# Forgetting attention: walked by query tile instead of by head, the sixteen leading keys of all heads joined into one tile

## The chip, the core and the metric

The kernel runs on one core of a Trainium2 chip. A core has five engines that run side by side, each with its own in-order list of instructions, tied together by semaphores: PE (matrix products; its weight loads are listed as PEld), DVE (vector work), ACT (activation functions and copies), POOL (GpSimd) and SP (which starts DMAs). A matrix product writes into PSUM, eight banks of 512 numbers in each of 128 partitions; the other engines copy from there to SBUF. The metric is the device time of one execution in microseconds (us); lower is better.

## The reference

Three blocks are computed on 512 tokens of 1024 features in 32-bit floats: a gated delta-rule layer, a windowed attention, and a layer that mixes an mLSTM with a forgetting attention and ends with experts picked by product keys. The change lies in the forgetting attention alone. Sixteen learned tokens (`META`) are put ahead of the 512, so there are 528 keys; only the queries of the 512 tokens are needed. There are 8 heads of 64 features:

```python
logits = einsum('bhtd,bhsd->bhts', qh, kh[:, :, :end]) * scale   # qh, kh: RMS-normed
logits = logits + c[t] - c[s]            # c: running sum of log-sigmoid of a gate
logits = where(t >= s, logits, -inf)
p = softmax(logits, axis=-1)
out = einsum('bhts,bhsd->bhtd', p, vh[:, :, :end])
```

## The kernel before

The program is a chain of stages that hand their results on in SBUF. `stage_mlstm` comes ahead of the forgetting attention, and `stage_proj_turned` (tag `o2`), which multiplies the mixed features `y` with the output weights, behind it. The experts come last and take about half of the time.

`stage_forgetting_attention` works on 32 units, one for each pair of head `h` and tile `i` of 128 queries; `U` runs over the tiles inside the heads. The keys that a unit sees are the 16 leading ones and `i + 1` tiles of 128, so its `width(i)` is 144, 272, 400 or 528 columns. `S_TILES` lists the key tiles: number 0 has 16 rows, the others 128.

For each unit `u`, PE makes the scores in two halves (`scores`, L2395), 64 rows deep. DVE scales and biases them into `lg` (`logits`, L2480), adds the causal mask on the last 128 columns (`causal`, L2486), takes the row's maximum (`top`, L2490) and negates it (`shift`, L2494). ACT raises to the exponential in place and sums the row (`exp`, L2445, with a read of the accumulator). PE turns the exponentials over, key tile by key tile, into PSUM (`turn`, L2405 into bank `tp[0]`: the 16-row tile and the first two tiles; L2412 into `tp[1]`: the rest). ACT copies the first bank to `pt` (`take`, L2452 for the 16-row tile, L2453 for the others), DVE the second (L2501). PE multiplies each turned tile with the values (`mix`, L2424), `i + 2` products accumulated in bank `po[u % 2]`; DVE inverts the row's sum (L2515) and weighs the 64 finished columns into `y` (L2525).

`lg`, `pt`, the score banks and `po` are double, by the unit's parity. The order is written out by hand: PE's list goes `scores(u+3)`, `turn(u+1)`, `mix(u)` in each step; DVE's goes through the whole chain of `u+2`, then the inverse of `u`, its copy of `u+1`, and the weighing of `u`; ACT's goes `exp(u+2)`, `take(u+1)`. The logits of unit `u` wait until unit `u-2` has been turned over, since both use the same half of `lg`.

Two other pieces of work are laid between the units. `KeyScale` normalizes the keys in 8 parts of 264 columns: PE sums their squares (`sums`, L2333), ACT takes roots (L2318), and DVE inverts (L2343) and scales (L2345). The first two parts are scaled ahead of the units, the others at the units in `KEYS_AT`, since a head pair's keys are needed only when it is reached. `MlstmOut` finishes the mLSTM's output in nine DVE steps, one at every third unit from `OUT_FROM` on; five of them are 2048 columns wide, one needs a square of ACT (L2257), one a root of POOL (L2261).

Ahead of the first `turn`, PE runs `WARM` = 8 products of the identity with constants into `po` (L2431), whose results nobody reads.

## Time and profile before

| | |
|---|---|
| time, median of 3 runs | 3031.1 us (3027.63 to 3033.08) |
| span of the profiled execution | 3143.4 us; no other time of that execution is listed |
| PE busy | 2513.9 us, 80% |
| DVE busy | 1811.6 us, 58% |
| mean granted clock of PE over the span | 0.864 |
| forgetting attention, from the first key square's sum to the output projection's first row | 1506.28 to 1656.57 us of the span |

All times in the trace are counted from the span's start. The granted clock is given as a share of 2.4 GHz; in this trace it is 1.00 or 0.50 (1.2 GHz) at any moment, and a figure between is a mean over a stretch. A matrix product of 32-bit floats is two records; a transposition is one. The records of PE overlap, as a record's end takes in the way through the array, so what a step occupies is read from one start to the next start.

### The profile page before, as it was taken

The page shows a single profiled execution, that of the slowest core. Times are in us where ns is not written, and L with a number is a line of the kernel's source. Part 1 is how long each engine was busy: PE and PEld are TensorE (multiplying, and loading weights), DVE is VectorE, ACT ScalarE, POOL GpSimd, SP SyncE. Part 2 cuts the span into 40 slices and gives each one's busy share as a digit, 9 for nine tenths or more (in the row PEclk, how much of TensorE's full clock was granted, in tenths as well). Part 3 has the DMA queues.
Part 4 walks back from the last instruction along what each step waited for, and adds up shares of the span by engine and source line. Part 5 has one row for each costly group of instructions (what it writes and reads, how often), then busy time and mean ns, then how long its engine had stood idle before and what let it go on. Part 6 is the DMA issues. An engine that isn't in the chain of part 4 may idle for free. (4 is left out here: it accounts for less than half of the span.)

```text
span 3143.4 us, 31729 instructions
## 1 busy us (share of the span) xinstructions
PE 2513.9 (80%) x10649; PEld 1759.3 (56%) x10649; DVE 1811.6 (58%) x3538; ACT 976.6 (31%) x2413; POOL 1153.0 (37%) x1001
## 2 busy tenths in 40 slices
PE   6998998898999888999998799976001337999995
PEld 5667888776867777986676544432001235444442
DVE  5664333543212841613562779887877779555555
ACT  4532333223122532423322233332003777111111
POOL 0003233432422123000002266655666643555554
PEclk9999998999998989899658899988555558999998
DMA  3221000222322012221002699998999875999998
GB/s 124 81 68 41 14 14 16 81 82 68 107 70 91 1 41 68 82 81 55 4 1 87 244 363 360 328 354 323 349 375 367 333 287 192 405 402 396 397 398 316
DMA packets 215791, 586.63 MB, mean 187 GB/s; under 512 B 21968, under 2 KB 75632, under 8 KB 215376
## 3 DMA queue, kind: packets, MB, share of 16 engines
q0 software_dynamic: 110592, 402.70, 34.1%
q1 hardware_dynamic: 105040, 181.94, 16.7%
q8 instruction: 84, 1.38, 0.2%
q14 instruction: 75, 0.61, 0.1%
HBM read 582.38 MB, written 2.20 MB: 186 GB/s over the span
## 5 line engine op out<-in xcount | busy, mean ns | idle before, releaser
L2902 POOL DMA_INDIRECT expert_weights<-in_peer_u,expert_ids x384 | 371.6, 968 | 207.2 <-issue 108.1
L3187 PE MATMUL ex_lone<-expert_weights,ex_diag 128*128 128x512 f32 x512 | 246.7, 636 | 65.1 <-ACT ex_diag L3059 47.2
L2962 DVE CUSTOM_DVE_ANT_0 expert_weights<-expert_weights,ex_lone 128x1024 f32<-128x1024 f32 x244 | 282.3, 1217 | 25.2 <-issue 25.2
L3217 PE MATMUL qu_qp<-weights_raw,expert_weights 128*128 128x512 f32 x512 | 244.9, 600 | 7.4 <-DMA weights_raw<-in_peer_v 6.3
L3217 PE MATMUL qu_sp<-weights_raw,expert_weights 128*128 128x512 f32 x512 | 240.6, 592 | 0.0
L3048 ACT ACTIVATE ex_small<-expert_dots 128x1 f32<-128x1 f32 x256 | 51.1, 200 | 558.8 <-DVE expert_dots L2962 496.2
L3187 PEld LDWEIGHTS ex_lone<-expert_weights,ex_diag 128*128 128x128 f32 x512 | 102.2, 204 | 198.7 <-issue 194.8
L2902 POOL DMA_INDIRECT expert_weights<-in_peer_v,expert_ids x128 | 125.6, 981 | 138.4 <-PE ex_lone L3187 74.0
L3217 PEld LDWEIGHTS qu_qp<-weights_raw,expert_weights 128*128 128x128 f32 x512 | 92.1, 189 | 142.8 <-issue 74.9
L3217 PEld LDWEIGHTS qu_sp<-weights_raw,expert_weights 128*128 128x128 f32 x512 | 97.3, 190 | 122.5 <-issue 122.5
L2962 DVE CUSTOM_DVE_ANT_0 expert_weights<-expert_weights,ex_build 128x1024 f32<-128x1024 f32 x122 | 142.0, 1217 | 32.0 <-ACT ex_build L3112 14.2
L3210 PE MATMUL ex_build<-ex_hots 128*128 128x128 f32 x344 | 75.4, 389 | 94.1 <-ACT ex_hots L3101 54.0
L3201 PE MATMUL ex_build<-consts,expert_keys 128*128 128x128 f32 x4 | 1.4, 449 | 182.4 <-DVE expert_gates L2974 182.4
L2962 DVE CUSTOM_DVE_ANT_0 xn<-xn 128x1024 f32<-128x1024 f32 x64 | 78.5, 1226 | 98.2 <-DMA xn<-in_peer_u,expert_ids 98.1
L976 POOL TENSOR_TENSOR dc_em<-dc_dec,early_consts 128x512 f32<-128x512 f32 x8 | 11.2, 1416 | 329.6 <-ACT dc_dec L941 329.6
L3210 PEld LDWEIGHTS ex_build<-ex_hots 128*128 128x128 f32 x344 | 64.8, 281 | 104.4 <-ACT ex_hots L3101 61.4
L2902 POOL DMA_INDIRECT x_sb<-in_peer_v,expert_ids x64 | 64.7, 1012 | 126.7 <-DVE x_sb L2993 116.8
L162 PE MATMUL pd_ps<-h_t_hi,pd_w_hi 128*128 128x512 f32 x256 | 104.7, 409 | 4.3 <-DVE pd_w_lo L421 4.3
L3201 PEld LDWEIGHTS ex_build<-consts,expert_keys 128*128 128x128 f32 x4 | 0.6, 204 | 183.5 <-DVE expert_gates L2974 183.5
L164 PE MATMUL pd_ps<-h_t_hi,pd_w_lo 128*128 128x512 f32 x256 | 102.4, 400 | 0.0
L163 PE MATMUL pd_ps<-h_t_lo,pd_w_hi 128*128 128x512 f32 x256 | 101.4, 396 | 0.0
L2902 POOL DMA_INDIRECT xn<-in_peer_u,expert_ids x64 | 85.0, 1328 | 19.5 <-issue 19.5
(541 smaller groups left out, 6642.0 us busy)
## 6 DMA issues: line engine op xcount, KB each, us to landing
weights_raw<-in_peer_v SPq DMA_DIRECT2D x128, 512.0 KB
weights_raw<-in_a_w_in SPq DMA_DIRECT2D x24, 1024.0 KB
weights_raw<-in_b_w_in SPq DMA_DIRECT2D x16, 1024.0 KB
weights_raw<-in_w_in SPq DMA_DIRECT2D x14, 1024.0 KB
weights_raw<-in_peer_query SPq DMA_DIRECT2D x11, 1024.0 KB
weights_raw<-in_a_w_out SPq DMA_DIRECT2D x8, 1024.0 KB
weights_raw<-in_b_w_out SPq DMA_DIRECT2D x8, 1024.0 KB
expert_weights<-in_peer_u,expert_ids POOLq DMA_INDIRECT x384
```

What stands on the lines that cost most here:

```text
L162: nc.tensor.matmul(out, lhs[0], rhs[0], start=start, stop=False)
L163: nc.tensor.matmul(out, lhs[0], rhs[1], start=False, stop=False)
L164: return nc.tensor.matmul(out, lhs[1], rhs[0], start=False, stop=stop)
L976: nc.gpsimd.tensor_tensor(w4(em[j][:, :]), w4(dec[j][:, :]), core.e[:, C_LE:C_LE + P].unsqueeze(1).to_broadcast([P, TT, P]), ALU.mult).the ...
L2902: nc.gpsimd.indirect_dma_start(out=row, out_offset=None, in_=table, in_offset=bass.IndirectOffsetOnAxis(ap=ids[:, tile, s:s + 1], axis=0)) ...
L2962: nc.vector.tensor_tensor_reduce(u, u, row, 1.0, 0.0, ALU.mult, ALU.add, dot[:, tile % 2, s:s + 1]).then_inc(dotted, 1)
L3048: then(nc.scalar.activation(small[:, 0, at:at + 1], dot[:, tile % 2, s:s + 1], ACT.Gelu))
L3187: last = nc.tensor.matmul(acc[FIRST][half][:, :], diag[:, s % DIAGS, :], v_row(FIRST, s)[:, half * 512:(half + 1) * 512], start=False, sto ...
L3201: last = nc.tensor.transpose(build_ps[at % 2][:, n * P:(n + 1) * P], src, ident)
L3210: last = nc.tensor.matmul(build_ps[at % 2][:, t * P:(t + 1) * P], hot(g, 1)[:, t, :], hot(g, 0)[:, t, :], start=True, stop=True)
L3217: last = nc.tensor.matmul(acc[tile][half][:, :], w_t[:, k, b, :], v_block(b)[:, half * 512:(half + 1) * 512], start=False, stop=b == BLOCK ...
```

## The change

`U` now runs over the heads inside the tiles: units 0 to 7 are the eight heads of the first query tile, 8 to 15 those of the second, and so on. The parts of `KeyScale` are counted so that parts 0 to 3 are the first 264 key columns of the four head pairs and 4 to 7 the second; with `KEYS_AT` they are scaled at units 0, 2, 4, 6, 8 and 10. `OUT_FROM` goes from 5 to 7.

The 16 leading keys leave `turn`, `take` and `mix`. POOL copies the 16 exponentials of each unit into a tile `exps` of 8 heads by 16 keys (`gather`), 128 columns when a query tile is through; PE turns that once per query tile (`MetaKeys.turn`), ACT copies it (`keep`), and one product of 128 rows by 512 columns adds all heads' leading keys to the bank (`mix_meta`). Its other operand, `values`, has the leading keys' values of head `h` in rows 16 h to 16 h + 15 and columns 64 h to 64 h + 63 and zeros elsewhere; POOL, PE and DVE make it once at the start (`copy_identity`, `spread_values`, `place_values`), in the room of a tile of ones that is no longer needed.

All heads of a query tile accumulate into one bank, `po[i % 2]`, 64 columns each; only the first product of the tile has `start`. DVE inverts the eight row sums and weighs the 512 columns in one instruction per query tile (`invert`, `weigh`), behind the logits of the next tile's third unit. `tp` is double by the unit's parity, and ACT makes the whole copy of a unit's turned tiles. The constant products (`WARM`) are gone.

```diff
--- before.py
+++ after.py
@@ -2308,7 +2308,7 @@
...
-        self.part = lambda u: k_t[:, u // 2, u % 2 * HALF2:(u % 2 + 1) * HALF2]
+        self.part = lambda u: k_t[:, u % 4, u // 4 * HALF2:(u // 4 + 1) * HALF2]
...
-WARM = 8
-OUT_FROM, OUT_EVERY = 5, 3
-KEYS_AT = {1: 2, 3: 3, 8: 4, 10: 5, 16: 6, 18: 7}
+OUT_FROM, OUT_EVERY = 7, 3
+KEYS_AT = {0: 2, 2: 3, 4: 4, 6: 5, 8: 6, 10: 7}
+class MetaKeys:
...
+        self.values = core.one[:, 0:HF * DF]
...
+    def spread_values(self, pe, bank):
+        pe.wait_ge(self.copied, 1)
+        self.nc.tensor.matmul(bank[:, :], self.copies[:, :, :].rearrange("m h k -> m (h k)"), self.v[0:META, 0, :], start=True, stop=True).then_inc(self.spread, 1)
+    def place_values(self, dve, bank):
...
+        nc.vector.tensor_tensor(self.values.rearrange("p (h d) -> p h d", h=HF), bank[:, :].rearrange("p (h d) -> p h d", h=HF),
+                                self.pick[:, :].unsqueeze(2).to_broadcast([P, HF, DF]), ALU.mult).then_inc(self.placed, 1)
+    def gather(self, pool, i, h, exps):
+        self.nc.gpsimd.tensor_copy(self.exps[:, i % 2, h, :], exps).then_inc(self.gathered, 1)
+    def turn(self, pe, i, to):
+        pe.wait_ge(self.gathered, HF * (i + 1))
+        self.nc.tensor.transpose(to, self.exps[:, i % 2, :, :].rearrange("p h m -> p (h m)"), self.core.c[:, C_IDENT:C_IDENT + P]).then_inc(self.turned, 1)
+    def keep(self, act, i, turned):
+        act.wait_ge(self.turned, i + 1)
+        self.nc.scalar.activation(self.exps_t[:, :], turned, ACT.Copy).then_inc(self.kept, 1)
 def stage_forgetting_attention(nc, core, qk, v, rq, negc, y, beside):
@@ -2355,24 +2397,27 @@
...
-    U = [(h, i) for h in range(HF) for i in range(TT)]
-    nb = lambda u: sum(1 for w in range(u + 1) if U[w][1] >= 2)
+    U = [(h, i) for i in range(TT) for h in range(HF)]
+    last_of_tile = lambda u: U[u][0] == HF - 1
     with core.stage() as ctx:
         out = MlstmOut(nc, core, ctx, *beside)
+        meta = MetaKeys(nc, core, ctx, v)
...
+        meta_turned = lambda i: po[(i + 1) % 2][:, 3 * P:4 * P]
...
@@ -2380,77 +2425,91 @@
         @block.gpsimd
         def _(pool):
-            out.root(pool)
+            meta.copy_identity(pool)
+            for u, (h, i) in enumerate(U):
+                pool.wait_ge(expd, u + 1)
+                if h == 0 and i >= 2:
+                    pool.wait_ge(meta.turned, i - 1)
+                meta.gather(pool, i, h, lg[:, u % 2, 0:META])
+                if u == OUT_FROM + 5 * OUT_EVERY + 1:
+                    out.root(pool)
         @block.tensor
         def _(pe):
             def scores(u):
                 h, i = U[u]
-                if i == 0 and h % 2 == 0:
-                    pe.wait_ge(keys.scaled, h + 2)
+                if i < 2 and h % 2 == 0:
+                    pe.wait_ge(keys.scaled, 4 * i + h // 2 + 1)
...
+                if u == 1:
+                    pe.wait_ge(meta.placed, 1)
                 if u >= 2:
                     pe.wait_ge(biased, u - 1)
...
             def turn(u):
                 h, i = U[u]
                 pe.wait_ge(expd, u + 1)
-                if u:
-                    pe.wait_ge(act_taken, u)
-                for j in range(min(3, i + 2)):
-                    rows, c, _t = S_TILES[j]
-                    last = nc.tensor.transpose(tp[0][0:rows, j * P:(j + 1) * P], lg[:, u % 2, c:c + rows], ident)
-                last.then_inc(turned_a, 1)
-                if i >= 2:
-                    if nb(u) > 1:
-                        pe.wait_ge(dve_taken, nb(u) - 1)
-                    for j in range(3, i + 2):
-                        rows, c, _t = S_TILES[j]
-                        last = nc.tensor.transpose(tp[1][:, (j - 3) * P:(j - 2) * P], lg[:, u % 2, c:c + rows], ident)
-                    last.then_inc(turned_b, 1)
+                if u >= 2:
+                    pe.wait_ge(taken, u - 1)
+                for j in range(1, i + 2):
+                    _rows, c, _t = S_TILES[j]
+                    last = nc.tensor.transpose(tp[u % 2][:, (j - 1) * P:j * P], lg[:, u % 2, c:c + P], ident)
+                last.then_inc(turned, 1)
             def mix(u):
                 h, i = U[u]
-                if u >= 2:
-                    pe.wait_ge(weighted, u - 1)
-                pe.wait_ge(act_taken, u + 1)
-                if i >= 2:
-                    pe.wait_ge(dve_taken, nb(u))
-                for j in range(i + 2):
-                    rows, c, _t = S_TILES[j]
-                    last = nc.tensor.matmul(po[u % 2][:, 0:DF], pt[0:rows, u % 2, j, :], v[0:rows, j, h * DF:(h + 1) * DF], start=(j == 0), stop=(j == i + 1))
+                if h == 0 and i >= 1:
+                    pe.wait_ge(meta.kept, i)
+                if h == 0 and i >= 2:
+                    pe.wait_ge(weighted, i - 1)
+                pe.wait_ge(taken, u + 1)
+                for j in range(1, i + 2):
+                    last = nc.tensor.matmul(po[i % 2][:, h * DF:(h + 1) * DF], pt[:, u % 2, j - 1, :], v[:, j, h * DF:(h + 1) * DF],
+                                            start=(h == 0 and j == 1), stop=False, skip_group_check=True)
                 last.then_inc(mixed, 1)
+            def mix_meta(i):
+                pe.wait_ge(meta.kept, i + 1)
+                nc.tensor.matmul(po[i % 2][:, :], meta.exps_t[:, :], meta.values, start=False, stop=True, skip_group_check=True).then_inc(tiled, 1)
+            meta.spread_values(pe, sc[1][1])
             keys.sums(pe)
             for u in range(3):
                 scores(u)
             pe.wait_ge(keys.rooted, keys.N)
-            for n in range(WARM):
-                nc.tensor.matmul(po[n % 2][:, :], ident, core.e[:, C_LEVEL:C_LEVEL + 512], start=True, stop=True)
             turn(0)
             for u in range(len(U)):
                 if u + 3 < len(U):
                     scores(u + 3)
                 if u + 1 < len(U):
                     turn(u + 1)
+                    if last_of_tile(u + 1):
+                        i = U[u + 1][1]
+                        if i >= 1:
+                            pe.wait_ge(weighted, i)
+                        meta.turn(pe, i, meta_turned(i))
                 mix(u)
+                if last_of_tile(u):
+                    mix_meta(U[u][1])
         @block.scalar
         def _(act):
             def exp(u):
-                i = U[u][1]
+                h, i = U[u]
                 act.wait_ge(shifted, u + 1)
-                nc.scalar.activation(lg[:, u % 2, 0:width(i)], lg[:, u % 2, 0:width(i)], ACT.Exp, bias=col(u, 1), accum_out=col(u, 2)).then_inc(expd, 1)
+                if h == 0 and i >= 2:
+                    act.wait_ge(weighted, i - 1)
+                nc.scalar.activation(lg[:, u % 2, 0:width(i)], lg[:, u % 2, 0:width(i)], ACT.Exp, bias=col(u, 1), accum_out=total[:, i % 2, 0, h:h + 1]).then_inc(expd, 1)
             def take(u):
-                act.wait_ge(turned_a, u + 1)
+                act.wait_ge(turned, u + 1)
                 if u >= 2:
                     act.wait_ge(mixed, u - 1)
-                n = min(2, U[u][1] + 1)
-                nc.scalar.activation(pt[0:META, u % 2, 0, :], tp[0][0:META, 0:P], ACT.Copy)
-                nc.scalar.activation(pt[:, u % 2, 1:1 + n, :], tp[0][:, P:P + n * P].rearrange("p (j t) -> p j t", t=P), ACT.Copy).then_inc(act_taken, 1)
+                n = U[u][1] + 1
+                nc.scalar.activation(pt[:, u % 2, 0:n, :], tp[u % 2][:, 0:n * P].rearrange("p (j t) -> p j t", t=P), ACT.Copy).then_inc(taken, 1)
...
+                    if last_of_tile(u + 1):
+                        i = U[u + 1][1]
+                        if i:
+                            act.wait_ge(tiled, i)
+                        meta.keep(act, i, meta_turned(i))
...
@@ -2472,9 +2536,8 @@
                 hw = width(i) // 2
                 dve.wait_ge(scored, u + 1)
                 if u >= 2:
-                    dve.wait_ge(turned_a, u - 1)
-                    if nb(u - 2):
-                        dve.wait_ge(turned_b, nb(u - 2))
+                    dve.wait_ge(turned, u - 1)
+                    dve.wait_ge(meta.gathered, u - 1)
...
-            def take(u):
-                i = U[u][1]
-                if i >= 2:
-                    dve.wait_ge(turned_b, nb(u))
-                    dve.wait_ge(mixed, u - 1)
-                    nc.vector.tensor_copy(pt[:, u % 2, 3:i + 2, :], tp[1][:, 0:(i - 1) * P].rearrange("p (j t) -> p j t", t=P)).then_inc(dve_taken, 1)
+            def invert(i):
+                dve.wait_ge(expd, HF * (i + 1))
+                return own.mark(nc.vector.reciprocal(total[:, i % 2, 1, :], total[:, i % 2, 0, :]))
+            def weigh(i, inverse):
+                own.after(inverse)
+                dve.wait_ge(tiled, i + 1)
+                nc.vector.tensor_tensor(y[:, i, HM * DM:].rearrange("p (h d) -> p h d", h=HF), po[i % 2][:, :].rearrange("p (h d) -> p h d", h=HF),
+                                        total[:, i % 2, 1, :].unsqueeze(2).to_broadcast([P, HF, DF]), ALU.mult).then_inc(weighted, 1)
+            meta.place_values(dve, sc[1][1])
...
-            take(0)
             for u, (h, i) in enumerate(U):
                 if u + 2 < len(U):
                     logits(u + 2)
                     shift(u + 2, top(u + 2, causal(u + 2)))
-                dve.wait_ge(expd, u + 1)
-                inverse = own.mark(nc.vector.reciprocal(col(u, 3), col(u, 2)))
-                if u + 1 < len(U):
-                    take(u + 1)
-                own.after(inverse)
-                dve.wait_ge(mixed, u + 1)
+                if h == 0 and i >= 1:
+                    weigh(i - 1, invert(i - 1))
                 stage, at = divmod(u - OUT_FROM, OUT_EVERY)
                 if at == 0 and 0 <= stage < MlstmOut.STEPS:
                     out.advance(dve, stage)
                 if u in KEYS_AT:
                     keys.scale(dve, KEYS_AT[u])
-                nc.vector.tensor_scalar(y[:, i, HM * DM + h * DF:HM * DM + (h + 1) * DF], po[u % 2][:, 0:DF], col(u, 3), None, ALU.mult).then_inc(weighted, 1)
+            weigh(TT - 1, invert(TT - 1))
...```

PE's list at one step of the units, before (the start of the first head's second step; `fa_sc` are the scores' banks, `fa_tp` those of the turned tiles, `fa_po` those of the output, `fa_lg` the exponentials):

```order
L2395 MATMUL fa_sc<-fqk_t 128x264 x2
L2405 MATMUL fa_tp<-consts,fa_lg 16x128
L2405 MATMUL fa_tp<-consts,fa_lg 128x128 x2
L2424 MATMUL fa_po<-vf,fa_pt 128x64 x2
L2395 MATMUL fa_sc<-fqk_t 128x72 x2
L2405 MATMUL fa_tp<-consts,fa_lg 16x128
L2405 MATMUL fa_tp<-consts,fa_lg 128x128 x2
L2412 MATMUL fa_tp<-consts,fa_lg 128x128
L2424 MATMUL fa_po<-vf,fa_pt 128x64 x3
```

And now, at the last two steps of the first query tile (`mk_exps` is the gathered tile, `mk_exps_t` its turned copy, `one_sb` holds the spread values):

```order
L2449 MATMUL fa_sc<-fqk_t 128x136 x2
L2460 MATMUL fa_tp<-consts,fa_lg 128x128
L2388 MATMUL fa_po<-consts,mk_exps 128x128
L2471 MATMUL fa_po<-vf,fa_pt 128x64
L2449 MATMUL fa_sc<-fqk_t 128x136 x2
L2460 MATMUL fa_tp<-consts,fa_lg 128x128 x2
L2471 MATMUL fa_po<-vf,fa_pt 128x64
L2477 MATMUL fa_po<-one_sb,mk_exps_t 128x512
```

Each unit has lost one transposition (the 16-row one) and one product; one transposition and one wide product stand at the end of the tile.

PE's list at the start of the stage, before (`ks_sq` are the squares of the keys, `early_consts` and `consts` constants):

```order
L2333 MATMUL fa_po<-ks_sq,early_consts 128x264 x2
L2395 MATMUL fa_sc<-fqk_t 128x72 x2
L2395 MATMUL fa_sc<-fqk_t 128x136 x2
L2395 MATMUL fa_sc<-fqk_t 128x200 x2
L2431 MATMUL fa_po<-early_consts,consts 128x512 x8
L2405 MATMUL fa_tp<-consts,fa_lg 16x128
L2405 MATMUL fa_tp<-consts,fa_lg 128x128
```

And now (the first row follows directly on the sums of the query squares; `mk_copies` are eight copies of a 16 by 16 identity):

```order
L2373 MATMUL fa_sc<-vf,mk_copies 128x512
L2333 MATMUL fa_po<-ks_sq,early_consts 128x264 x2
L2333 MATMUL fa_tp<-ks_sq,early_consts 128x264
L2333 MATMUL fa_po<-ks_sq,early_consts 128x264 x2
L2333 MATMUL fa_tp<-ks_sq,early_consts 128x264
L2333 MATMUL fa_po<-ks_sq,early_consts 128x264 x2
L2449 MATMUL fa_sc<-fqk_t 128x72 x6
L2460 MATMUL fa_tp<-consts,fa_lg 128x128
```

One product has come ahead of the key sums, and the eight constant products ahead of the first transposition have gone.

DVE's list over one step with a key part, before (`ks_rt` are the roots, `fa_sm` the row's maximum and sum):

```order
L2480 SCALAR_TENSOR_TENSOR fa_lg<-fa_sc,rq,negc 128x136 x2
L2486 TENSOR_TENSOR fa_lg<-fa_lg,early_consts 128x128
L2490 TENSOR_REDUCE fa_sm<-fa_lg 128x1
L2494 TENSOR_SCALAR fa_sm<-fa_sm 128x1
L2515 RECIPROCAL fa_sm<-fa_sm 128x1
L2343 RECIPROCAL ks_rt<-ks_rt 128x264
L2345 SCALAR_TENSOR_TENSOR fqk_t<-fqk_t,ks_g,ks_rt 128x264
L2525 TENSOR_SCALAR y<-fa_po,fa_sm 128x64
```

And now, at the step in which the first query tile is weighed (`fa_total` are the eight sums):

```order
L2543 SCALAR_TENSOR_TENSOR fa_lg<-fa_sc,rq,negc 128x136 x2
L2549 TENSOR_TENSOR fa_lg<-fa_lg,early_consts 128x128
L2553 TENSOR_REDUCE fa_sm<-fa_lg 128x1
L2557 TENSOR_SCALAR fa_sm<-fa_sm 128x1
L2561 RECIPROCAL fa_total<-fa_total 128x8
L2566 TENSOR_TENSOR y<-fa_po,fa_total 128x512
L2343 RECIPROCAL ks_rt<-ks_rt 128x264
L2345 SCALAR_TENSOR_TENSOR fqk_t<-fqk_t,ks_g,ks_rt 128x264
```

The inverse, the copy and the weighing of each unit have gone from DVE's list; one inverse and one wide weighing per tile are left. The key parts, spread over heads 0 to 4 before, stand in the first eleven units.

## Rows read from the trace of the kernel before

**Rows 1.** Stretches: length, busy time of five engines, PE's clock, DMA share, GB/s.
```profile
1511.00:1527.90 16.90, 16.12 (x63) 8.93 (x61) 8.51 (x26) 6.91 (x20) 0.00 (x0) 1.00 0.00 0
1527.90:1656.30 128.40, 122.76 (x426) 93.90 (x425) 83.22 (x238) 33.34 (x119) 2.91 (x1) 0.50 0.00 1
```

**Rows 2.** PE in order of time, one head: start, us, line, names, shape, count.
```profile
1572.84 2.13 PE L2395 MATMUL fa_sc<-fqk_t 64*128 64x264 f32 x4
1574.90 0.81 PE L2405 MATMUL fa_tp<-consts,fa_lg 128*16 128x128 f32 x3
1575.64 1.30 PE L2424 MATMUL fa_po<-vf,fa_pt 16*128 16x64 f32 x4
1576.87 1.13 PE L2395 MATMUL fa_sc<-fqk_t 64*128 64x72 f32 x4
1577.93 0.81 PE L2405 MATMUL fa_tp<-consts,fa_lg 128*16 128x128 f32 x3
...
1586.62 0.59 PE L2405 MATMUL fa_tp<-consts,fa_lg 128*16 128x128 f32 x2
1587.14 2.58 PE L2424 MATMUL fa_po<-vf,fa_pt 16*128 16x64 f32 x10
1589.66 0.81 PE L2395 MATMUL fa_sc<-fqk_t 64*128 64x264 f32 x1
```

**Rows 3.** Waits from 1522.3 to 1656.3: engine, line, released by: total, times, longest.
```profile
PE fa_tp L2405 <- ACT fa_pt L2453: 5.6, 6, 1.4
```

**Rows 4.** Timeline around the key sums, the constant products and the first transposition.
```profile
1506.28 2.12 PE L2333 MATMUL fa_po<-ks_sq,early_consts 128*128 128x264 f32 x4 [0.69 <-ACT ks_sq L2322]
1515.78 7.13 PE L2431 MATMUL fa_po<-early_consts,consts 128*128 128x512 f32 x16
1516.06 0.18 ACT L2445 ACTIVATION_READ_ACCUMULATOR fa_lg<-fa_lg,fa_sm 128x1 f32 x1
1522.75 0.38 PE L2405 MATMUL fa_tp<-consts,fa_lg 128*16 128x128 f32 x2
```

**Rows 5.** PE in order of time, mLSTM stage, a wide product at the lower clock.
```profile
1473.99 2.07 PE L2185 MATMUL ml_pm<-m_row,c_sb 4*128 4x512 f32 x2
1475.99 5.34 PE L2190 MATMUL ml_ps<-mqk_t 128*16 128x512 f32 x10
```

**Rows 6.** Timeline, DVE's chain of a widest and a narrowest unit, and ACT behind each.
```profile
1561.38 0.89 DVE L2480 SCALAR_TENSOR_TENSOR fa_lg<-fa_sc,rq,negc 128x264 f32<-128x264 f32 x2
1563.55 0.73 ACT L2445 ACTIVATE fa_lg<-fa_lg,fa_sm 128x528 f32<-128x528 f32 x1 [5.46 <-DVE fa_sm L2494]
1563.88 0.48 DVE L2480 SCALAR_TENSOR_TENSOR fa_lg<-fa_sc,rq,negc 128x72 f32<-128x72 f32 x2
1565.25 0.42 ACT L2445 ACTIVATE fa_lg<-fa_lg,fa_sm 128x144 f32<-128x144 f32 x1 [0.45 <-DVE fa_sm L2494]
```

**Rows 7.** Groups of the stage by line and shape: count, busy us, mean ns, idle before.
```profile
L2343 DVE RECIPROCAL ks_rt<-ks_rt 128x264 f32<-128x264 f32 x8 | 14.4, 1802 | 8.2 <-issue 4.8 <-PE fa_po L2424 1.7 <-ACT ks_rt L2318 1.6
L2345 DVE SCALAR_TENSOR_TENSOR fqk_t<-fqk_t,ks_g,ks_rt 128x264 f32<-128x264 f32 x8 | 4.0, 494 | 0.3
L2288 DVE TENSOR_TENSOR y<-y,mo_r 128x2048 f32<-128x2048 f32 x1 | 2.3, 2293 | 2.8 <-issue 2.8
L2525 DVE TENSOR_SCALAR y<-fa_po,fa_sm 128x64 f32<-128x64 f32 x32 | 8.9, 279 | 20.3 <-PE fa_po L2424 20.2
```

**Rows 8.** Groups of POOL over the whole span: its smallest copy.
```profile
L1823 POOL COPY wa_lg<-wa_snk 128x4 f32<-128x4 f32 x32 | 6.0, 188 | 23.9 <-DVE wa_snk L1797 20.6 <-ACT wa_lg L1748 3.3
```

**Rows 9.** Timeline, POOL's one instruction of the stage and DVE beside it.
```profile
1612.20 2.91 POOL L2261 TENSOR_TENSOR mo_r<-mo_r,consts 128x16 f32<-128x16 f32 x1 [121.27 <-DVE mo_r L2285]
1613.14 0.29 DVE L2486 TENSOR_TENSOR fa_lg<-fa_lg,early_consts 128x128 f32<-128x128 f32 x1
```

**Rows 10.** Stretch inside the windowed attention, columns as in rows 1.
```profile
1070.00:1080.00 10.00, 8.73 (x74) 7.79 (x74) 8.94 (x18) 5.14 (x19) 1.72 (x4) 1.00 0.01 2
```

More of the change, by code:

```diff
@@ L2353, in stage_forgetting_attention @@
 def stage_forgetting_attention(nc, core, qk, v, rq, negc, y, beside):
     sem = lambda n: nc.alloc_semaphore(f"fa_{n}")
-    (scored, biased, step, shifted, expd, turned_a, turned_b, act_taken, dve_taken, mixed, weighted) = map(sem, (
-        "scored", "biased", "step", "shifted", "expd", "turned_a", "turned_b", "scalar_taken", "vector_taken", "mixed", "weighted"))
+    (scored, biased, step, shifted, expd, turned, taken, mixed, tiled, weighted) = map(sem, (
+        "scored", "biased", "step", "shifted", "expd", "turned", "taken", "mixed", "tiled", "weighted"))
@@ L2360, in stage_forgetting_attention @@
     ident = core.c[:, C_IDENT:C_IDENT + P]
-    U = [(h, i) for h in range(HF) for i in range(TT)]
-    nb = lambda u: sum(1 for w in range(u + 1) if U[w][1] >= 2)
+    U = [(h, i) for i in range(TT) for h in range(HF)]
+    last_of_tile = lambda u: U[u][0] == HF - 1
     with core.stage() as ctx:
         lg = sb(nc, ctx, "fa_lg", [P, 2, T2])
-        pt = sb(nc, ctx, "fa_pt", [P, 2, 5, P])
-        sm = sb(nc, ctx, "fa_sm", [P, 3, 4])
+        pt = sb(nc, ctx, "fa_pt", [P, 2, 4, P])
+        sm = sb(nc, ctx, "fa_sm", [P, 3, 2])
+        total = sb(nc, ctx, "fa_total", [P, 2, 2, HF])
```

16 lines of the change are left out of this document (added).

## The prediction

> **What bounds the kernel now.** I read the stretches of the stage first, then PE's instructions in order, then the waits, and last the timeline at both ends of the stage.
>
> The stretches [rows 1] show the forgetting attention as a PE-bound stage at PE's lower clock: from 1527.90 to 1656.30 PE is busy 122.76 of 128.40 us, DVE 93.90, ACT 83.22, POOL 2.91, and the granted clock is 0.50, that is 1.2 GHz. Ahead of it, from 1511.00 to 1527.90, it is 1.00. The DMA share is 0.00, so no transfer can hide what the stage gains or be late when it ends sooner. PE's waits inside the stage come to 5.6 us in 6 places, all for ACT's copy of the turned tiles [rows 3]. So a step taken from PE's list is paid out nearly in full, and an added one costs its whole duration.
>
> PE in order of time [rows 2] gives the prices at this clock, from start to start. Head: 1572.84 to 1589.66 = 16.82 us for four units. Scores: 1574.90 - 1572.84 = 2.06 for the widest (528 keys), 1577.93 - 1576.87 = 1.06 for the narrowest. Transpositions: three take 1575.64 - 1574.90 = 0.74, two 1587.14 - 1586.62 = 0.52, so 0.22 each and 0.08 for the start. Products: two take 1576.87 - 1575.64 = 1.23, five 1589.66 - 1587.14 = 2.52, so 0.43 each and 0.37 for the start. With one transposition and one product less, a narrowest unit takes 1.06 + 0.30 + 0.80 = 2.16 and a widest 2.06 + 0.96 + 2.09 = 5.11; by a straight line between them the two others take some 3.1 and 4.1.
>
> **The change part by part.**
>
> A. The leading keys leave each unit: four transpositions and four products fewer per head, 4 x 0.22 + 4 x 0.43 = 2.60, in eight heads **-20.8 us**, all on PE's list.
>
> B. Once per query tile one transposition (0.30 with its start) and one 128x512 product come in. The product's price has two rows. The constant products took 1522.75 - 1515.78 = 6.97 us for 16 records at the upper clock [rows 4], 0.436 per record, 0.87 per product, so 1.74 at half the clock; a 4-row product of the same 512 columns took 1475.99 - 1473.99 = 2.00 [rows 5] at the lower clock. I take 1.8, nearer to the one with 128 rows: 2.1 x 4 = **+8.4** (8.2 to 9.2).
>
> C. The start. PE now spends 1515.78 to 1522.75 on the constant products, while the first exponential with its read is through at 1516.06 + 0.18 = 1516.24 [rows 4]. The first transposition then needs only its semaphore, for which I allow 0.8 with PE's own order, so without the products it starts near 1517.05: -5.7. One wide product is put ahead of the key sums, 2.0 us; 0.69 of it lies in the idle time that PE has there [rows 4], so +1.3. Its two companions, POOL's copy of an identity and DVE's masking, are needed only by the first wide product, a whole tile later. Net **-4.4**.
>
> D. The constant products leave behind them a stretch at the upper clock, 1522.75 to 1527.90, 5.2 us [rows 1, 4]. At half the clock PE's work in it takes twice as long, but the units there are narrow and partly wait for DVE and ACT, so I count half of it: **+2.6**, between 0 and 5.2. Here the Trainium skill speaks against the change: "TensorE: Matmul & The Clock Gate", Part 1, says that the clock is throttled by default and that activity releases it, so taking away dense work ahead of a stage could hold PE at half speed in what follows. By that rule alone the sum would lose the upper clock for the whole stage; the trace has only those 5.2 us of it to lose, and they are in the term already.
>
> E. Waits inside the stage. In the first query tile all units are narrow for PE, and DVE becomes late. DVE's chain of a narrow unit takes 1565.25 - 1563.88 = 1.37 to the start of the exponential, of a widest 1563.55 - 1561.38 = 2.17 [rows 6], so some 1.6 for a second-tile unit. DVE does six narrow chains, two of the second tile and four key parts (1.80 + 0.49 = 2.30 each [rows 7]) while PE is in the first tile: 6 x 1.37 + 2 x 1.64 + 4 x 2.30 = 20.7, against PE's 8 x 2.16 = 17.3: 3.4 of wait. In the second tile two key parts, the weighing, and the first steps of the mLSTM's output, one of them up to 2.29 [rows 7], come beside units of some 3.1 on PE: 8 x 1.64 + 2 x 2.30 + 0.7 + 3 x 1.5 (my estimate for a step, between 0.7 and 2.29) = 22.9 against 24.8, with lumps that PE's two units of lead don't always cover; I allow 2. Later tiles have PE at 4 to 5 a unit, and DVE below 3. Together 5.4, in place of the 5.6 of before [rows 3], which came from ACT, and which go since `tp` is double now: **-0.2**, between -4 and +5.
>
> What is costed at nothing is hidden so. DVE's inverse, its copy of the second bank and 28 of 32 weighings leave an engine that PE does not wait for in the wide tiles, so they return nothing there. ACT takes over the second bank's copy; a 528-column exponential takes 0.73 and a 144-column one 0.42 [rows 6], so exponential and copy stay below 1.5 per unit, against 2.16 on PE. POOL's copy of 16 columns has no row in the stage: a 128x4 copy takes 0.188 [rows 8], and a 128x16 power 2.91 [rows 9]. I take 0.2, since it is a copy too. Even 2.91 leaves POOL one copy per unit, behind the exponential, with the logits of two units later waiting for it: a loop of 1.4 + 0.4 + 2.9 + 0.3 = 5.0 per two units, 2.5 each, above PE's 2.16 by 0.3 in the first tile alone, some 2 us with DVE's wait there as a cover.
>
> A second rule is weighed here. The Trainium skill's "SBUF — State Buffer", section "Who interferes with whom", has a DVE instruction with two SBUF inputs and a GpSimd instruction shut each other out of SBUF. In this trace POOL worked from 1612.20 to 1615.11, and DVE's causal mask, which has two SBUF inputs, started in it at 1613.14 and took 0.29 [rows 9]; nothing was held up. By the rule 32 copies would hold DVE for 32 x 0.19 = 6.1, of which 8 x 0.19 = 1.5 count, in the first tile; by the row none, and the sum goes by the row.
>
> F. The ends. Three units' scores lie ahead of the first transposition, where PE would wait for the first exponential anyway. Before, they were of 72, 136 and 200 columns a half, at 1.06 and, by the straight line to 264 columns, 1.4 and 1.7: 4.2; now all three are narrow, 3.2. PE does 1.0 less of its work for nothing: **+1.0**. At the end one weighing of 512 columns stands between the last product and the next stage where one of 64 columns took 0.28; it lies between 0.28 and the 2.29 of a 2048-column step [rows 7]; by their slope 0.28 + 448 x 2.01 / 1984 = 0.73, so **+0.4**.
>
> Sum: -20.8 + 8.4 - 4.4 + 2.6 - 0.2 + 1.0 + 0.4 = -13.0. The profiled execution's span is 3143.4, 112.3 above the runs' median of 3031.1; the stage has no transfer in it, so I carry the difference over unchanged: profile 3130.4, median **3018.1**. Of the terms' ends, B gives -0.2 to +0.8, D +-2.6, E -4 to +5, POOL up to 2; together, as they seldom all go one way, 3013 to 3024 for the forecast alone.
>
> **The rivals.**
>
> The clock rises in the wide tiles. The list is denser now, and the windowed attention, which has the same sequence of scores, transpositions and products, ran at 1.00 from 1070 to 1080 with PE busy 8.73 of 10.00 [rows 10]. Against it: PE was busy 96% of 128.40 us here and stayed at 0.50 [rows 1]. If it rises for the last tile, a unit is then bound by DVE, 2.17 and its share of wide steps (5 x 2.3 over 15 units, 0.77) = 2.94 in place of 5.11: 8 x 2.17 = 17.4 off, to 3000.7. Only the second half of the tile: 3009.4.
>
> The tiles' ends drain (the slower side). All heads use one bank, and a bank is free for its next tile only when its wide product is through and DVE has weighed it; the wide product itself waits for POOL's last copy, a transposition in the other bank, and ACT's copy of it. If PE finds fewer than two units queued there, it stands for the last exponential and copy (0.6), the transposition (0.3), ACT's copy (0.6), the product (1.8), the weighing behind DVE's chain (1.9 + 0.7), and the next turned tile (0.9): 6.8 per end, 3 x 6.8 = +20.4, 3038.5. It decides from the point where DVE is less than one unit ahead at units 7, 15 and 23. Against it: two banks alternate, a bank is asked for again only a tile later, and 2 x 2.16 of products stand between the last copy and its use.
>
> The gain goes elsewhere: the stage ends 13 us sooner and what comes behind starts late all the same, at 3031. For it: the experts behind take half of the time. Against: DMA share 0.00 in the stage, and the output projection's first row comes as soon as the last weighing is through.
>
> **How the numbers follow.** Forecast 0.78, the clock's rise 0.12, the gain returned 0.06, the drain 0.04. What can be told from no change here is some 0.2%, 6.1 us: below 3025 is faster. Nearly all of the forecast's own range and all of the clock's lie there; I give 0.90 to faster, 0.06 to no change, 0.04 to slower. The range has to leave out two in ten: from 3005, between the two cases of the clock, to 3026, the forecast's end with some of a partial return.
>
> **What would show it.** PE's steps in the changed profile should be 2.16 for a narrowest and 5.11 for a widest unit, the wide product 1.74 to 2.00, four of them; POOL's copies near 0.2; waits for DVE in the first query tile of 3 to 4 us and none for ACT's copies; clock 0.50 from the start of the units to the end; and the output projection 13 us earlier against the key sums' start. A granted clock of 1.00 anywhere in the last two tiles, gaps on PE at units 8, 16 and 24, or a POOL copy above 1 us would make the forecast wrong, and a later stage longer than before would show the gain returned.

## The result, and the profile after

The changed kernel takes 3000.26 us (median of 4 runs, 2997.25 to 3002.44) where the kernel before took 3029.36 beside it: ratio 0.9905, interval 0.9891 to 0.9919, that is 28.8 us off, between 24.5 and 33.0. A second set of 4 runs gave 0.9903 (0.9875 to 0.9931). The forecast was 3018.1, the range 3005 to 3026: the direction was right, the size less than half of what came, and the time lies below the range. The profiled span, 2995.5, stands 148 us under the one of before, but 115 us of that lie behind the stage (3143.4 - 1656.57 = 1486.8 then, 2995.5 - 1623.68 = 1371.8 now), and the times, 29 us apart, do not show them; what counts is the stage.

From PE's end of the work ahead to the output projection's first row, the stage took 150.98 us before (1505.59, which is 1506.28 less its idle 0.69 [rows 4], to 1656.57) and takes 120.12 now (1503.56 to 1623.68): 30.9 off. PE in order of time in the changed kernel, columns as in [rows 2]; each start to the next is a step's price:

```profile
1503.56 2.07 PE L2373 MATMUL fa_sc<-vf,mk_copies 16*128 16x512 f32 x2
1505.55 2.13 PE L2333 MATMUL fa_po<-ks_sq,early_consts 128*128 128x264 f32 x4
...
1515.45 0.32 PE L2460 MATMUL fa_tp<-consts,fa_lg 128*128 128x128 f32 x1 [0.76 <-ACT fa_lg L2505]
...
1520.93 0.53 PE L2471 MATMUL fa_po<-vf,fa_pt 128*128 128x64 f32 x2
1521.39 1.13 PE L2449 MATMUL fa_sc<-fqk_t 64*128 64x72 f32 x4
1522.45 0.48 PE L2460 MATMUL fa_tp<-consts,fa_lg 128*128 128x128 f32 x1
1522.72 0.53 PE L2471 MATMUL fa_po<-vf,fa_pt 128*128 128x64 f32 x2
1524.86 1.13 PE L2449 MATMUL fa_sc<-fqk_t 64*128 64x72 f32 x4 [1.61 <-DVE fqk_t L2345]
...
1537.84 0.52 PE L2471 MATMUL fa_po<-vf,fa_pt 128*128 128x64 f32 x2
1538.15 2.02 PE L2477 MATMUL fa_po<-one_sb,mk_exps_t 128*128 128x512 f32 x2
1540.10 1.27 PE L2449 MATMUL fa_sc<-fqk_t 64*128 64x136 f32 x4
...
1595.06 1.38 PE L2471 MATMUL fa_po<-vf,fa_pt 128*128 128x64 f32 x6
1596.22 1.72 PE L2477 MATMUL fa_po<-one_sb,mk_exps_t 128*128 128x512 f32 x2
1597.88 1.15 PE L2449 MATMUL fa_sc<-fqk_t 64*128 64x264 f32 x4
...
1600.39 1.15 PE L2449 MATMUL fa_sc<-fqk_t 64*128 64x264 f32 x4
1601.48 0.66 PE L2460 MATMUL fa_tp<-consts,fa_lg 128*128 128x128 f32 x4
1601.97 1.00 PE L2471 MATMUL fa_po<-vf,fa_pt 128*128 128x64 f32 x8
1602.90 1.15 PE L2449 MATMUL fa_sc<-fqk_t 64*128 64x264 f32 x4
...
1623.68 0.66 PE L1265 MATMUL o_tp<-consts,y 128*128 128x128 f32 x2 [1.12 <-PEq L136]
```

Two things differ from the forecast. A narrowest unit costs 1.06 (scores, from 1521.39) + 0.27 (transposition, from 1522.45) + 0.46 (product, 1520.93 to 1521.39) = 1.79, not 2.16: for the product 0.80 was worked out from [rows 2]. And behind the third tile's wide product PE runs at the upper clock: a widest unit takes 1602.90 - 1600.39 = 2.51, where 5.11 was forecast. The stretches of the changed kernel, columns as in [rows 1]:

```profile
1554.00:1583.00 29.00, 29.00 (x100) 22.96 (x99) 19.15 (x46) 11.16 (x27) 1.57 (x8) 0.50 0.00 1
1583.00:1596.20 13.20, 13.20 (x45) 10.18 (x45) 6.53 (x18) 4.31 (x11) 3.45 (x4) 0.50 0.00 1
1597.40:1605.00 7.60, 7.60 (x47) 5.74 (x46) 6.04 (x12) 2.73 (x6) 1.53 (x2) 0.99 0.01 2
1605.00:1612.90 7.90, 7.26 (x49) 5.82 (x48) 7.62 (x16) 3.93 (x9) 1.97 (x3) 1.00 0.00 0
1612.90:1615.50 2.60, 0.00 (x0) 0.00 (x0) 2.50 (x6) 0.88 (x3) 0.00 (x0) 0.82 0.00 0
1617.00:1623.70 6.70, 5.58 (x20) 4.04 (x20) 0.69 (x1) 0.58 (x3) 0.00 (x0) 0.50 0.00 0
```

PE is busy without a gap for 42 us at 0.50. The clock rises near the end of the wide product that starts at 1596.22 (0.50 up to 1597.40) and stays at 1.00 until PE waits 2.69 us for an exponential, with DVE, whose logits that exponential needs, busy 2.50 of 2.60 us; the stage's tail runs at 0.50 again. The waits of the stage (columns as in [rows 3]) are no longer for ACT's copies but for DVE's key parts and for exponentials, and they have grown:

```profile
PE fa_sc L2449 <- DVE fqk_t L2345: 8.5, 6, 2.1
PE fa_tp L2460 <- ACT fa_lg L2505: 3.9, 3, 2.7
...
PE fa_sc L2449 <- DVE fa_lg L2543: 0.7, 1, 0.7
...
PE fa_po L2388 <- POOL mk_exps L2384: 0.4, 1, 0.4
```

### The profile page after: what moved, and what is told of

Same layout as the page of the kernel before. It is cut to its first block and busy times, and to the rows that moved or that the text cites. A ratio compares the mean times of both kernels' runs of the same rounds, so it can differ in the third digit from the quotient of the medians.

```text
span 2995.5 us, 31412 instructions
## 1 busy us (share of the span) xinstructions
PE 2464.0 (82%) x10551; PEld 1731.1 (58%) x10551; DVE 1810.2 (60%) x3468; ACT 976.1 (33%) x2385; POOL 1159.4 (39%) x1034
## 5 line engine op out<-in xcount | busy, mean ns | idle before, releaser
L3024 DVE CUSTOM_DVE_ANT_0 expert_weights<-expert_weights,ex_lone 128x1024 f32<-128x1024 f32 x244 | 290.9, 1220 | 10.3 <-DMA expert_weights<-in_peer_u,expert_ids 4.3
L3249 PE MATMUL ex_lone<-expert_weights,ex_diag 128*128 128x512 f32 x512 | 240.5, 625 | 34.0 <-ACT ex_diag L3121 34.0
```

The costliest lines, as they stand in the source:

```text
L3024: nc.vector.tensor_tensor_reduce(u, u, row, 1.0, 0.0, ALU.mult, ALU.add, dot[:, tile % 2, s:s + 1]).then_inc(dotted, 1)
L3249: last = nc.tensor.matmul(acc[FIRST][half][:, :], diag[:, s % DIAGS, :], v_row(FIRST, s)[:, half * 512:(half + 1) * 512], start=False, sto ...
```

## The experiments

Two things could hold the 18 us that the stage gained beyond the forecast (30.9 for 13.0): that the 16-row product had been dearer than its share (theory R), and the clock's rise, which could be the new order's doing (O), the wide product's (W) or that of the denser list (D). A second question was what DVE and the constant products cost.

**The 16-row tile made 128 rows wide, in the kernel before** (pad16).

```diff
-  transpose(tp[0][0:rows, ...], lg[:, u % 2, c:c + rows], ident)
+  transpose(tp[0][:, ...], lg[:, u % 2, c:c + P], ident)
-  matmul(..., pt[0:rows, u % 2, j, :], v[0:rows, j, ...])
+  matmul(..., pt[:, u % 2, j, :], v[:, j, ...])   # vf[:, 0, :] zeroed first
```

> The kernel before, with the leading keys' tile handled as 128 rows in every unit: its transposition takes 128 columns of the exponentials, its product 128 rows, of which 112 meet zero values; count of instructions, order and loops stay. Theory R: the 16-row product is dear because it stands between instructions of 128 rows. A unit's products then go from 0.77 + 0.43 n to 0.43 (n + 1) at the lower clock, two of them from 1.23 to about 0.9; 32 x 0.34 = 10.9 us come off, 3018 us beside 3029. Theory S: every chain of products pays 0.34 at its first product, whatever its rows: two products still take 1.23, and the time stays within 2 us of the kernel before. If the granted clock rises late in the stage here too, up to 15 us more come off, and density of PE's list alone lifts it.

Measured: 3021.08 beside 3030.3, ratio 0.9964 (0.9950 to 0.9978): 10.9 us off by the ratio. PE in order of time, one head:

```profile
1538.60 0.95 PE L2424 MATMUL fa_po<-vf,fa_pt 128*128 128x64 f32 x4
1539.49 1.13 PE L2395 MATMUL fa_sc<-fqk_t 64*128 64x72 f32 x4
```

Two products now take 0.89, with nothing removed and eight times the rows in one of them; before, 1.23 [rows 2]. The stage goes from 150.3 (first key sum to output projection) to 140.3, and the clock stays 0.50 (1530.00 to 1646.30). Theory R holds, S falls: the 16-row product cost 0.43 + 0.34 = 0.77, the others 0.43. The Trainium skill, "TensorEngine Tiling (Array Packing)", section "Key Properties", says that changing the tiling mode drains the engine; if the 16-row product is such a change, 0.34 us per unit at 0.50 is in keeping with it, but what PE does in that time no row here shows.

**The order alone** (order_only): the kernel before, with `U` by tile, and the parts, `KEYS_AT` and `OUT_FROM` of the changed kernel.

> The kernel before, with the units walked by query tile and the key parts counted and placed as in the changed kernel; the 16-row transpositions and products, the per-unit weighing, the constant products stay. Theory J (the gain is in joining the leading keys): PE's steps per unit stay (1.06 + 0.52 + 1.23 = 2.81 for a narrowest), the first tile is no longer bound by DVE by much (8 x 2.81 = 22.5 against DVE's 21 plus its inverses, copies and weighings, 25), the clock stays at 0.50, and the time is 0 to 5 us above the kernel before, 3029 to 3034. Theory O (the order by itself puts the wide units together and lets the clock rise in them): 1.00 in the last tile, some 15 us off, 3012 to 3016.

Measured: 3042.97, ratio 1.0040 (1.0029 to 1.0051). Its stretch and its longest waits:

```profile
1520.00:1662.60 142.60, 124.79 (x428) 94.56 (x427) 82.85 (x234) 32.81 (x115) 2.91 (x1) 0.50 0.00 1
```

```profile
PE fa_sc L2395 <- DVE fqk_t L2345: 15.0, 6, 2.6
```

Theory O falls: the clock stays at 0.50. J has the sign, but 12 us, not 5: the key parts are late six times. In this kernel's DVE list a key part stands behind the wait for its unit's products, and the timeline shows it: PE starts a unit's products at 1520.79 (1.30 us), DVE, idle for 1.20, starts the key part at 1522.19, and PE's next scores follow at 1524.58. Walking by tile costs by itself, and pays only by what it makes possible.

**Eight narrow products for the wide one** (thin, thin_look).

```diff
-  matmul(po[i % 2][:, :], exps_t, values, ...)
+  for h in range(HF): matmul(po[i % 2][:, h * DF:(h + 1) * DF], exps_t, values[:, h * DF:(h + 1) * DF], ...)
```

> The changed kernel, with the wide product of a tile cut into eight products of 64 columns into the same bank: 8 x 0.43 = 3.44 in place of 1.8 at the lower clock, 4 x 1.6 = 6.6 us more by itself. Theory W (the wide product at the third tile's end is what lifts the clock): the clock stays at 0.50 through the last tile, six units cost 4.70 in place of 2.51, 13 us more on top: 3018 to 3022. Theory D (the denser list of the wide units lifts it): the clock rises within a unit or two of the same place, 3004 to 3009.

> The kernel with eight narrow products in place of the wide one, once more, for its trace alone, since its runs had mean clocks from 0.875 to 0.880. If the wide product alone lifts the clock: 0.50 through the last tile again. If the density of the last units is at the edge and the clock rises in some runs: a rise somewhere in the third or last tile, in this run or not, and where it rises six units cost 2.51 in place of 4.70.

Measured: 3008.77 (3002.38 to 3017.75), ratio 0.9915 (0.9897 to 0.9933); once more, in a single run, 3005.88. The stretches of the first trace, from the third tile's narrow products on:

```profile
1602.86:1606.41 3.55, 3.55 (x17) 3.43 (x18) 1.28 (x5) 0.83 (x2) 0.20 (x1) 0.50 0.00 0
1606.41:1641.30 34.89, 33.81 (x130) 28.60 (x129) 18.32 (x31) 8.37 (x18) 4.40 (x5) 0.50 0.00 0
```

and of the second:

```profile
1594.80:1624.00 29.20, 29.20 (x109) 24.16 (x109) 18.04 (x34) 8.43 (x18) 3.82 (x6) 0.50 0.00 0
1624.00:1629.90 5.90, 4.78 (x40) 4.57 (x39) 1.54 (x3) 0.80 (x3) 0.80 (x1) 0.92 0.01 3
```

In neither trace does the clock rise at the second or third tile's end. In the second it rises in the last unit's transpositions (0.50 up to 1624.80, 0.88 over the next 0.40 us), so a rise can come without a wide product near it. The first gives the rise its price: from the third tile's leading products to the output projection, 1641.34 - 1602.86 = 38.48 here and 1623.68 - 1596.22 = 27.46 in the changed kernel; less 2 x (3.55 - 1.95) for the narrow products themselves, **7.8 us**. The times don't bear theory W out: the median, 3008.77, lies in theory D's range (3004 to 3009) and not in W's (3018 to 3022), and by the ratios this kernel is 0.0010, some 3 us, above the changed one, with intervals that overlap. Of its four runs, which spread over 15 us, only the slowest (3017.75) has a trace. So W rests on the two traces alone.

**The changed kernel again** (after_look).

> The changed kernel once more, for a second trace and beside the next two. If its rise of the clock is a fixed property of its list: again 1.00 from the third tile's wide product on, 2998 to 3003. If the wide products only give an occasion that a run takes or not: a rise at the second or the third tile's wide product or at none, 2997 to 3014 from run to run.

Measured: 2997.19 (2989.96 to 3003.42). Its trace repeats the first:

```profile
1554.00:1596.40 42.40, 42.40 (x143) 33.34 (x144) 25.86 (x63) 15.66 (x37) 5.02 (x12) 0.50 0.00 1
1597.40:1612.90 15.50, 14.94 (x94) 11.56 (x92) 13.62 (x27) 6.67 (x15) 3.50 (x5) 0.99 0.00 1
```

**The constant products put back** (warm): `WARM` = 8 ahead of `turn(0)`.

> The changed kernel, with the eight constant products of the kernel before put back ahead of the first transposition. Theory F (they were paid in full): the first transposition starts some 5.5 us later, and the upper clock that they leave behind goes on past them for a few us, in a tile where PE waits for DVE anyway, so nothing of it comes back: 5 to 6 us above the changed kernel, 3005 to 3007, and the clock falls within 6 us of the last one. Theory K (they keep the clock up for what follows): the first tile runs at 1.00, its units start to be bound by DVE alone, 2 to 4 us come back, 3001 to 3004; if the clock held into the second tile, 2990.

Measured: 3008.01, ratio 0.9925 (0.9908 to 0.9941), 7.8 above the changed kernel's first median. Its start:

```profile
1514.48 8.83 PE L2484 MATMUL fa_po<-early_consts,consts 128*128 128x512 f32 x16
1523.15 0.27 PE L2460 MATMUL fa_tp<-consts,fa_lg 128*128 128x128 f32 x1
```

From the first key sum (1504.66) to the first transposition it takes 18.5 where the changed kernel takes 1515.45 - 1505.55 = 9.9: 8.6 more. From there to the first wide product it takes 1545.23 - 1523.15 = 22.08, the changed kernel 1538.15 - 1515.45 = 22.70: the upper clock gives back 0.6, since DVE is the bound there. Theory F, dearer than the expected 5.5 because the clock fell as the constants began: it is 0.50 from 1514.7 to 1518.0, and the 16 records take 8.67 us for the 6.97 of before. In this trace the clock rose at the second tile's wide product (1570.72) and not at the third's.

**DVE's wide steps moved ahead** (early_out): `OUT_EVERY` 2 for 3.

> The changed kernel, with the mLSTM's output steps at every second unit from unit 7 on in place of every third, so that the five wide steps lie at units 13 to 23, none in the last tile. Theory: in the last tile PE's waits for DVE (0.46 + 2.69 + 0.37 = 3.5 us) go, the clock doesn't fall before the end, and the tail after the last exponential runs at twice the speed (some 3 us): 6 to 8 us off the changed kernel, 2992 to 2994; POOL's copies in the last tile take 0.2 to 0.3 and none 1.3. Rival: the wide steps now hold up the second and third tile, PE waits there, and the clock doesn't rise or rises later: 3000 to 3012.

Measured: 2996.2, ratio 0.9881 (0.9860 to 0.9901). The last tile:

```profile
1599.90:1619.40 19.50, 17.46 (x117) 14.09 (x116) 11.79 (x28) 8.43 (x21) 1.18 (x6) 1.00 0.00 1
```

The clock holds to the end, and the stage takes 1619.39 - 1507.59 = 111.8 from the first key sum, 6.3 less than the changed kernel's 118.1. The trace is as expected; the medians show 4, to 2996.2 where 2992 to 2994 was expected, and the interval overlaps the changed kernel's.

**Key parts one unit earlier** (keys_early): `KEYS_AT = {0: 2, 1: 3, 3: 4, 5: 5, 7: 6, 9: 7}` in the kernel above.

> The kernel with the mLSTM's output steps at every second unit, and five of the six key parts scaled one unit earlier (units 1, 3, 5, 7, 9 in place of 2, 4, 6, 8, 10). Theory P (PE and DVE take turns in waiting: scores wait for a key part that is scaled just ahead of need, then DVE waits for the transposition behind it): PE's waits for the key parts, 8.5 us, fall to 4 or less, DVE's idle time in the first two tiles goes, 2 to 4 us off, 2992 to 2994. Theory V (DVE is simply full there): the same waits under another name, within 1 us of 2996.

Measured: 2992.44, ratio 0.9872 (0.9854 to 0.9889), not to be told from the kernel above. Waits and two stretches:

```profile
PE fa_sc L2449 <- DVE fa_lg L2543: 2.7, 5, 0.9
PE fa_tp L2460 <- ACT fa_lg L2505: 2.5, 5, 0.9
PE fa_sc L2449 <- DVE fqk_t L2345: 2.2, 1, 2.2
```

```profile
1556.70:1566.40 9.70, 8.84 (x57) 7.27 (x56) 7.77 (x22) 3.99 (x12) 3.39 (x4) 1.00 0.01 2
1581.00:1616.30 35.30, 34.23 (x119) 26.23 (x118) 13.13 (x33) 9.20 (x20) 1.19 (x6) 0.50 0.00 0
```

The waits for key parts fall from 8.5 to 2.2 (theory P), but those for logits and exponentials rise from 2.4 in early_out's trace to 5.2, so part of them only changes its name, as theory V had it. And the rise came at the second tile's wide product, ended with a wait for DVE, and did not come again: in this trace the last tile ran at 0.50.

**Constant products behind the wide ones** (lift: three after the second tile, in the early_out kernel; end_lift: two after the third tile, both_lift: two after the second and the third, in the keys_early kernel).

```diff
   mix_meta(i)
+  for n in range({2: 2}.get(i, 0)):          # both_lift: {1: 2, 2: 2}
+      matmul(po[(i + 1) % 2][:, :], ident, core.e[:, C_LEVEL:C_LEVEL + 512], start=True, stop=True)
```

> The kernel with the mLSTM's output steps at every second unit, and three constant products of 512 columns behind the second tile's wide product, ahead of the third tile's first products. Theory D (dense work lifts the clock, and then the units' own work keeps it up): the clock is 1.00 through the third tile, whose six or seven remaining units then take DVE's time, some 3.0 with its wide steps, in place of PE's 3.63: 4 to 5 us off, against 3 x 1.7 = 5.1 for the products: within 3 us of 2996. Rival: PE's waits for DVE let the clock fall again inside the third tile, and the last tile's rise comes at another place or not at all: 3000 to 3012.

> The kernel with output steps at every second unit and earlier key parts, whose trace had no rise in the last tile, with two constant products of 512 columns behind the third tile's wide product: three dense products in a row ahead of the last tile. Theory W (dense wide products lift the clock, and the last tile's units keep it up, since DVE is ahead there): 1.00 from within these products to the stage's end in every run, 3 x 0.9 to 1.7 us for the two, six units at 2.51 in place of 4.70 and the tail at half its time: 2986 to 2991, closer together than the 2990 to 3001 of the kernel without them. Rival: the rise depends on something else in the run, and this costs 2 to 3 us: 2993 to 2997.

> As the run with two constant products at the third tile's end, and two more at the second tile's end. By theory W the third tile's first five units also run at 1.97 in place of 3.63, until DVE's wide steps make PE wait: 8.3 us off against 2 to 3 for the products, 2981 to 2987. Rival: DVE's steps let the clock fall sooner, and the gain is eaten by the products: within 2 us of the run with the two at the third tile's end.

Measured: lift 2998.78, ratio 0.9902 (0.9883 to 0.9922); end_lift 2981.47, 0.9838 (0.9804 to 0.9873); both_lift 2986.62, 0.9853 (0.9826 to 0.9881). End_lift's stretches:

```profile
1562.90:1595.50 32.60, 32.60 (x110) 25.28 (x110) 23.95 (x49) 10.20 (x26) 8.08 (x9) 0.50 0.00 1
1595.50:1597.30 1.80, 1.80 (x4) 0.81 (x4) 1.30 (x5) 0.47 (x1) 0.00 (x0) 0.50 0.03 9
1597.30:1599.20 1.90, 1.90 (x6) 0.62 (x4) 0.69 (x1) 0.36 (x2) 0.20 (x1) 0.98 0.00 0
1599.20:1618.60 19.40, 17.39 (x116) 14.02 (x115) 11.09 (x27) 7.91 (x18) 0.99 (x5) 1.00 0.00 0
```

The rise comes as the two products start, whose results nobody reads (1597.34 to 1599.16, 1.8 us), and carries through the whole last tile. This is the fastest version here by its median, 45 us under the kernel before; its interval lies just below the changed kernel's beside it (0.9875 to 0.9931). That the two products do it is not shown: the interval overlaps that of the keys_early kernel (0.9854 to 0.9889), and early_out's trace has the same rise without them. Nor are the runs closer together, as was expected: two took 2972 and 2974, two 2989 and 2990, and the trace is of one of the slower two. Both lifts shorten the stage further in the trace (1618.64 - 1512.58 = 106.1 against 1618.63 - 1508.76 = 109.9), but the times don't tell the two apart. One lift at the second tile alone has a rise there and at the third tile, with a stage of 1614.36 - 1505.99 = 108.4 against early_out's 111.8, and no gain in the times.

## Why the prediction was wrong

The bound was read rightly (PE's list at 0.50, nothing to hide behind), and the sum began with the right terms. It went wrong in one price, in the choice of a rival, and in one wait. The stage shows -30.9 where -13.0 was forecast:

- **Term A, mis-sized: -20.8 forecast, 32 x (0.25 + 0.77) = -32.6 by the measured prices.** The failed step is "0.43 each and 0.37 for the start" [rows 2]. Two rows, for two and for five products, fix a slope and an intercept; I took the intercept for a start that every chain pays, while it belongs to the 16-row product, which every chain had. Pad16 took it out without taking a product away. A narrowest unit lost 1.23 - 0.46 = 0.77 with that product and 0.52 - 0.27 = 0.25 with the transposition, where 0.43 and 0.22 were forecast; a widest unit at 0.50 lost as much, from 5.73 in order_only's trace to 4.70 in thin's. 11.8 us of the miss.
- **The clock: the forecast of 0.50 to the end fell, and the rival that it rises in the last tile came in.** Its time, 3000.7, met the measured one by accident: it priced the rise at 17.4 on top of -13.0. The rise is worth 7.8 here: five units of the tile run whole behind it (5 x (4.70 - 2.51) = 10.95, an estimate from the two traces), 0.46 + 2.69 us go to waits behind DVE, and the tail is back at 0.50. I held against it that PE was busy 96% of 128 us at 0.50 [rows 1]. That is no argument: PE was busy 100% of 42 us at 0.50 in the changed kernel too. What the traces show instead is a matter of place. Each of the eight traces of kernels with wide products, 128 rows by 512 columns, has a rise at the second or third tile's end, at the wide product or the constant ones behind it; pad16, order_only and the two of thin, which lack them, have none there. That the wide product causes it is not shown: the first tile's raises the clock in none of the eight, the second thin trace has a rise without one, and thin's times don't tell. The Trainium skill's "TensorE: Matmul & The Clock Gate", Part 1, which I used only against the missing constant products, says that activity releases the clock; the rises at the wide products are in keeping with it, the 42 us at 0.50 with PE busy throughout are not, and there the trace decides.
- **Term C: -4.4 forecast, -5.3 measured** (1522.75 - 1505.59 = 17.16 ahead of the first transposition before, 1515.45 - 1503.56 = 11.89 now). The spread product took 1.99, as priced. 0.9 of the miss.
- **Term E: 5.4 us of waits in the first two tiles forecast, 8.5 for the key parts measured**, 3.1 the other way. The DVE load was about right (20.7 us forecast for the first tile, which took 1538.15 - 1515.45 = 22.70), but PE's cheaper units left it uncovered, and each key part was scaled just behind the need: keys_early removes 6.3 of the 8.5, of which 2.8 come back as other waits.
- **Term B** holds: the wide product and the mix ahead of it take 1540.10 - 1537.84 = 2.26 for 1.8 + 0.46, the added transposition 0.21. Of **Term F** the weighing holds, 0.692 for 0.73; its +1.0 for the scores and **Term D** (+2.6) can't be read off by themselves. Put back in the new order, the constants give 0.6.

With the measured sizes, and D and F as forecast: -13.0 - 11.8 - 7.8 - 0.9 + 3.1 = -30.4, against -30.9. That they lie so close is in part chance: with 0.6 for D's 2.6 the sum is -32.4.

- **The drain at the tiles' ends** did not come: PE's one wait there is 0.4, for POOL's last copy.
- **The gain going elsewhere** did not come either: of the stage's 30.9 the times show 28.8.
- **POOL's copy: 0.2 as taken in most units, but three of the last tile's took 1.33 to 1.35, above the 1 us that was named as a sign against the forecast.** The rule weighed and set aside shows here. Two timelines, the first of the changed kernel, the second of early_out, whose step is a reduction with one SBUF input:

```profile
1601.78 2.28 DVE L2288 TENSOR_TENSOR y<-y,mo_r 128x2048 f32<-128x2048 f32 x1
1602.79 1.33 POOL L2384 COPY mk_exps<-fa_lg 128x16 f32<-128x16 f32 x1 [4.16 <-ACT fa_lg L2505]
```

```profile
1564.39 2.29 DVE L2282 TENSOR_REDUCE mo_r<-mo_sq 128x16 f32<-128x2048 f32 x1 [0.75 <-ACT mo_sq L2257]
1565.03 0.20 POOL L2384 COPY mk_exps<-fa_lg 128x16 f32<-128x16 f32 x1 [2.65 <-ACT fa_lg L2505]
```

  The copy ends with DVE's two-input step and takes 1.33; beside the one-input step it takes 0.20, as "SBUF — State Buffer", "Who interferes with whom", of the Trainium skill has it. That section has the second to start blocked, whichever it is; in [rows 9], where POOL had started first, DVE's mask was not held, and for that case the row decides. Here DVE has started first and the price falls on POOL, no more than 0.4 of it on the path.

What stays open: what raises the clock, and why it rises at the second tile's end in one run and at the third's in another. Both traces of the changed kernel have it at the third; keys_early's has it at the second and end_lift's, whose list is the same up to there, at the third, so the list alone doesn't decide. How many of thin's untraced runs had a rise, and what end_lift's two faster runs did, is open too.

## What to carry to other kernels

An intercept from two rows that share an instruction is not a fixed cost: find a row without that instruction, or make one, before it is left in the sum. Where PE runs at 0.50 for a whole stage, a high busy share is no ground to rule out a rise; price one by the units that lie behind it, with the next engine's load as their floor. Once PE's units get cheaper, look again at every wait that they covered.

## What the hardware showed

A 16-row product among 128-row ones costs 0.34 us more at 1.2 GHz than one of 128 rows of the same width (0.77 against 0.43). PE busy without a gap is not PE at its upper clock: it stayed at 1.2 GHz for 42 us so, in both traces of the changed kernel. A POOL copy of 128x16 took 1.33 us beside a DVE instruction with two SBUF inputs that had started first, and 0.20 beside one with a single SBUF input.
